# Value weights ahead of query weights, and low halves between the scores

### What is the reference?

```python
proj = h @ w_in[l]
q, kc, vc, kslc, vslc, kwin, vwin, gates, z = jnp.split(proj, splits, axis=-1)
k_cmp = compress(kv(kc), cmp_pe_k[l], cmp_k_w1[l], cmp_k_w2[l])
v_cmp = compress(kv(vc), cmp_pe_v[l], cmp_v_w1[l], cmp_v_w2[l])
o_cmp, o_slc, o_win = nsa_attention(q, k_cmp, v_cmp, heads(kslc), heads(vslc), heads(kwin), heads(vwin), rel_table)
nsa_out = (g[:, :, 0] * o_cmp + g[:, :, 1] * o_slc + g[:, :, 2] * o_win).reshape(B, T, NSA_WIDTH)
pool_out = pool_mixer(z, pool_w[l], pool_scale[l])
mix = jnp.concatenate([nsa_out, pool_out], axis=-1) @ w_out[l]
h = layer_norm(ALPHA * h + mix, ln1_g[l], ln1_b[l])
ffn = peer(h, peer_wq[l], peer_subkeys[l], peer_u[l], peer_v[l])
h = layer_norm(ALPHA * h + ffn, ln2_g[l], ln2_b[l])
```

### What was edited?

The two value units come before the eight query units, in the loads, in both splits and, for the first two blocks of tokens, on TensorE; they get their own places in `c2`. The third block follows the query projection in place of five multiplications that only kept TensorE busy, and the fourth stands between the scores. Four units, in place of none, are issued ahead of the wait for the bias line on its way out, and eight in place of four ahead of the wait for its way back. In the score stage ScalarE and VectorE split one W1 unit ahead of each pair of scores; before, nearly all W1 units were split ahead of the first score.

```diff
-U_QZ = 4
-U_V = U_QZ + KC
-U_W1 = U_V + 2
+U_V = 4
+U_QZ = U_V + 2
+U_W1 = U_QZ + KC
...
# loads
-        load(U_KSLC)
-        load(U_KWIN)
+        for n in range(U_KSLC, U_QZ):
+            load(n)
...
+        for n in range(U_QZ, RAW):
+            load(n)
         sp.wait_ge(frev_sb, 1)
         sp.dma_start(frev_d, frev).then_inc(frev_out, 16)
-        for n in range(U_QZ, U_QZ + KC // 2):
+        for n in range(RAW, U_QZ + KC - 2):
             load(n)
         sp.wait_ge(frev_out, 16)
...
-        for n in range(U_QZ + KC // 2, U_W1):
+        for n in range(U_QZ + KC - 2, U_W1):
             load(n)
# ScalarE
+        for n in range(U_QZ + 4, U_W1):
+            hi(n)
         v_out(0)
-        for s in range(2 * TILES):
-            exp(s)
+        hi(U_W1)
+        act.wait_ge(qz_done, KC)
+        nc.scalar.activation(q_rows[:], bank[Q_BANK][:], ACTF.Copy,
+                             scale=UNSCALE * DH ** -0.5).then_inc(q_evac, 1)
+        hi(U_W1 + 1)
+        act.wait_ge(qT_ps, 1)
+        nc.scalar.copy(q_sb[:].rearrange("p j t -> p (j t)"), bank[QT_BANK][:, 0:R * OWN]).then_inc(qT_evac, 1)
+        for pair in range(TILES):
+            hi(U_W1 + 2 + pair)
+            exp(2 * pair)
+            exp(2 * pair + 1)
+        for n in range(U_W1 + 6, U_OUT):
+            hi(n)
+        v_out(1)
# VectorE
+        lo(U_W1)
         dve.wait_ge(qz_done, KC)
...
-        for n in range(U_W1 + 3, U_W1 + 6):
-            lo(n)
+        lo(U_W1 + 1)
...
         for s in range(2 * TILES):
+            if s % 2 == 0:
+                lo(U_W1 + 2 + s // 2)
             scores(s)
-            if s == TILES - 1:
-                lo(U_W1 + 7)
-            elif s == 2 * TILES - 3:
+            if s == 2 * TILES - 3:
                 rescale(0)
+        lo(U_W1 + 6)
         rescale(1)
+        lo(U_W1 + 7)
# TensorE
+        pe.wait_ge(cmp_evac, 1)
+        values(range(0, 2)).then_inc(v_done, 1)
         pe.wait_ge(small_in, 16 * 4)
...
-        warm(KEEP_WARM[0], *warm_keys)
+        pe.wait_ge(k_evac, 2)
+        values(range(2, 3))
...
-        pe.wait_ge(cmp_evac, 1)
-        values(range(0, 1))
...
-        values(range(1, 2)).then_inc(v_done, 1)
         pe.wait_ge(qT_evac, 1)
         for s in range(2 * TILES):
             if s == TILES:
-                values(range(2, 3))
+                values(range(3, 4)).then_inc(v_done, 1)
...
-        values(range(3, 4), range(0, KC // 2))
...
-        values(range(3, 4), range(KC // 2, KC)).then_inc(v_done, 1)
```

More of the change, by code:

```diff
@@ L260, in parts @@
             s = c1[:, n]
-        elif n < U_V:
+        elif n < U_W1:
             s = c2[:, n - U_QZ]
-        elif n < U_W1:
-            s = c2[:, n - U_V]
         elif n < U_OUT:
@@ L286, in wait_for_place @@
     def wait_for_place(engine, n):
-        if U_V <= n < U_W1:
-            engine.wait_ge(qz_done, n - U_V + 1)
-        elif U_OUT <= n < U_OUT + 4:
+        if U_OUT <= n < U_OUT + 4:
             engine.wait_ge(proj_done, 4)
+        elif U_OUT + 4 <= n < U_OUT + 6:
+            engine.wait_ge(v_done, 2)
         elif U_OUT + 6 <= n < U_WQ:
             engine.wait_ge(frev_out, 16)
-        elif U_WQ <= n < U_WQ + 2:
+        elif U_WQ <= n < U_WQ + 4:
             engine.wait_ge(qz_done, KC)
-        elif U_WQ + 2 <= n < U_WQ + 4:
-            engine.wait_ge(v_done, 2)
         elif U_WQ + 4 <= n < U_WQ + 8:
@@ L502, in v_out @@
                                  bank[V_BANKS[half]][:], ACTF.Copy, scale=UNSCALE).then_inc(v_evac, 1)
-        v_out(0)
-        for s in range(2 * TILES):
-            exp(s)
+        for n in range(U_QZ, U_QZ + 2):
+            hi(n)
+        for br in range(2):
+            act.wait_ge(proj_done, U_KSLC + br + 1)
+            nc.scalar.activation(kT[:, br], bank[U_KSLC + br][:], ACTF.Copy, scale=UNSCALE).then_inc(k_evac, 1)
+            hi(U_QZ + 2 + br)
+        act.wait_ge(gates_ps, 1)
+        nc.scalar.activation(sig[:].rearrange("p b h -> p (b h)"), bank[GATE_BANK][:, 0:3 * HEADS], ACTF.Exp,
+                             scale=-1.0).then_inc(gates_exp, 1)
+        for n in range(U_QZ + 4, U_W1):
+            hi(n)
+        v_out(0)
+        hi(U_W1)
[10 more added lines that the diff above has]
+        for n in range(U_W1 + 6, U_OUT):
+            hi(n)
+        v_out(1)
         copy_pT(0)
@@ L525, in _ @@
                        bank[CMP_KV_BANK][0:N_CMP, 64:64 + GROUPS * DH]).then_inc(l2_evac, 1)
-        v_out(1)
         copy_pT(6)
@@ L661, in _ @@
         cmp_low(1)
-        for n in range(U_QZ, U_V):
+        for n in range(U_QZ, U_W1):
             lo(n)
@@ L675, in gate_rows @@
             nc.vector.tensor_scalar(gsel[:, :, 0], gsel[:, :, 0], row_ok_t[:], None, ALU.mult)
-        for n in range(U_V, U_W1):
-            lo(n)
         gate_rows()
-        for n in range(U_W1, U_W1 + 3):
-            lo(n)
+        lo(U_W1)
         dve.wait_ge(qz_done, KC)
         nc.vector.tensor_scalar(z_rows, bank[Z_BANK][0:ZT], UNSCALE, None, ALU.mult).then_inc(z_evac, 1)
-        for n in range(U_W1 + 3, U_W1 + 6):
-            lo(n)
+        lo(U_W1 + 1)
         dve.wait_ge(zT_ps, 1)
         nc.vector.tensor_copy(zp[:].rearrange("p g t -> p (g t)"), bank[ZT_BANK][:, 0:PG * ZT]).then_inc(zT_evac, 1)
-        lo(U_W1 + 6)
         def scores(s):
@@ L1064, in bias_line @@
             done.then_inc(frev_ps, 1)
-        warm_keys = parts(U_KC)[0][:, 0:P], x_hi[:, 0]
         pe.wait_ge(warm_ready, 1)
@@ L1088, in _, with values @@
                 key(n, c)
+        def values(tokens):
+            pe.wait_ge(lo_done, U_V + 2)
+            for tt in tokens:
+                ps = bank[V_BANKS[tt // 2]][:, (tt % 2) * 256:(tt % 2 + 1) * 256]
+                toks = slice(tt * P, (tt + 1) * P)
+                for c in range(KC):
+                    w = [a[:, (c % 4) * 256:(c % 4 + 1) * 256] for a in parts(U_V + c // 4)]
+                    done = three(ps, (x_hi[:, c, toks], x_lo[:, c, toks]), w, c == 0, c == KC - 1)
+            return done
+        pe.wait_ge(cmp_evac, 1)
+        values(range(0, 2)).then_inc(v_done, 1)
         pe.wait_ge(small_in, 16 * 4)
@@ L1127, in compress @@
             done.then_inc(l1_done, 1)
[L1129 to L1138, removed]
         def scores(s):
@@ L1193, in _ @@
         pe.wait_ge(z_evac, 1)
-        pe.wait_ge(k_evac, 2)
         for g in range(PG):
@@ L1410 @@
     w_v = chunks(np.concatenate([w_in[:, at[n]:at[n] + kv] for n in ("vslc", "vwin")], axis=1))
-    units[U_V:U_W1] = w_v.reshape(P, 2, D).transpose(1, 0, 2)
+    units[U_V:U_QZ] = w_v.reshape(P, 2, D).transpose(1, 0, 2)
     for kv_at, a in enumerate((cmp_k_w1, cmp_v_w1)):
@@ L1415 @@
     q_cols = [hd * DH + d for j in range(R) for hd in (j, j + R) for d in range(DH)]
-    units[U_QZ:U_V] = np.concatenate([w_in[:, q_cols], w_in[:, z0:]], axis=1).reshape(KC, P, D)
+    units[U_QZ:U_W1] = np.concatenate([w_in[:, q_cols], w_in[:, z0:]], axis=1).reshape(KC, P, D)
     for n, c in enumerate(WOUT_CHUNKS):
```

### What did one profiled run look like?

How to read it: one execution, slowest core, us unless ns; L and a number is a source line. 1 busy time by engine, 2 the same in 40 slices (tenths; PEclk the granted TensorE clock), 3 DMA queues, 4 the chain that set the end, 5 groups by cost and what they waited for, 6 DMA issues and landing times.

```text
span 369.2 us, 3392 instructions; the slowest of 8 cores (354.4 to 369.2 us)
## 1 busy us (share of the span) xinstructions
PE 211.5 (57%) x979; PEld 96.8 (26%) x979; DVE 255.9 (69%) x494; ACT 97.6 (26%) x184; POOL 207.4 (56%) x174
## 2 busy tenths in 40 slices
PE   7799389899996699200077530655900552003881
PEld 2245156576864244100011120110400110001120
DVE  3584588726677857988888777873767888775244
ACT  4574567710363319300210020300110310004000
POOL 0000000895148932887777888787888448888700
PEclk9999898855798855555566855555555566555987
DMA  7999999710597731989999999999999989999941
GB/s 173 298 251 237 340 363 294 287 59 0 175 348 185 274 109 15 308 267 318 306 368 414 316 323 332 328 327 309 349 324 338 320 297 280 320 334 324 325 151 28
DMA packets 30689, 98.87 MB, mean 268 GB/s; under 512 B 4261, under 2 KB 5541, under 8 KB 30670
## 3 DMA queue, kind: packets, MB, share of 16 engines
q0 software_dynamic: 18448, 67.12, 55.3%
q1 hardware_dynamic: 12222, 31.53, 27.6%
HBM read 98.09 MB, written 0.28 MB: 266 GB/s over the span
## 4 chain that ended last, share of the span: by engine, by line
DMA 31%; PE 23%; DVE 19%; POOL 12%; issue 7%; SPq 2%; ACT 2%; DVEq 2%; POOLq 1%
POOL ab L1038 12%; DMA ab<-in_v,own 11%; DMA ab<-in_u,own 10%; DMA ab<-in_units 7%; DVE c L905 7%; PE bank L1124 4%; DVE c L615 4%; PE bank L1348 4%; DMA ab<-in_xT 2%; PE bank L1126 2%; PE bank L1177 2%; PE bank L1170 1%; SPq L346 1%; ACT c L590 1%; PE bank L1048 1%
## 5 line engine op out<-in xcount | busy, mean ns | idle before, releaser
L1348 PE MATMUL bank<-ab,c 128*64 128x512 f32 x132 | 54.8, 941 | 122.1 <-ACT c L590 99.8
L1038 POOL DMA_INDIRECT ab<-in_u,own x64 | 81.2, 1268 | 38.3 <-issue 18.0
L905 DVE CUSTOM_DVE_ANT_0 c<-ab,cmp_in 128x1024 f32<-128x1024 f32 x64 | 78.4, 1226 | 24.1 <-DMA ab<-in_u,own 14.4
L1038 POOL DMA_INDIRECT ab<-in_v,own x63 | 75.3, 1195 | 19.2 <-issue 18.6
L615 DVE SCALAR_TENSOR_TENSOR c<-ab,c 128x1024 f16<-128x1024 f32 x36 | 48.2, 1366 | 12.0 <-ACT c L426 11.6
L924 DVE SCALAR_TENSOR_TENSOR c<-ab,own,c 128x1024 f32<-128x1024 f32 x30 | 38.5, 1284 | 23.6 <-DMA ab<-in_v,own 20.9
L1348 PEld LDWEIGHTS bank<-ab,c 128*64 128x64 f32 x132 | 10.5, 188 | 161.1 <-ACT c L590 101.6
L426 ACT ACTIVATE c<-ab 128x1024 f16<-128x1024 f32 x36 | 37.1, 1052 | 16.9 <-DMA ab<-in_units 16.9
L979 POOL TENSOR_TENSOR win_a<-zp 128x316 f32<-128x316 f32 x1 | 0.7, 712 | 63.8 <-DMA iota_t<-in_iota 63.8
L583 ACT ACTIVATE own<-own 128x16 f32<-128x16 f32 x4 | 0.9, 216 | 95.6 <-DVEq L907 95.6
L1124 PE MATMUL bank<-cmp_in,c 128*128 128x130 f16 x64 | 22.5, 411 | 0.0
(11 more groups left out here) (204 smaller groups left out, 376.1 us busy)
## 6 DMA issues: line engine op xcount, KB each, us to landing
ab<-in_units SPq DMA_DIRECT2D x44, 512.0 KB, 10.2
ab<-in_xT SPq DMA_DIRECT2D x8, 256.0 KB, 7.4
ab<-in_v,own POOLq DMA_INDIRECT x65, 10.0
ab<-in_units SPq DMA_DIRECT2D x4, 256.0 KB, 6.0
bias<-bias_line SPq DMA_DIRECT2D x2, 512.0 KB, 13.6
bias<-in_ln SPq DMA_DIRECT2D x2, 512.0 KB, 7.1
ab<-in_u,own POOLq DMA_INDIRECT x64
own<-in_xown SPq DMA_DIRECT2D x1, 576.0 KB, 10.7
```

The costliest lines, as they stand in the source:

```text
L905: nc.vector.tensor_tensor_reduce(out=junk, in0=ab[:, k], in1=h, scale=1.0, scalar=0.0, op0=ALU.mult, op1=ALU.add, accum_out=dot[:, i, k:k ...
L1038: pool.indirect_dma_start(out=ab[:, k], out_offset=None, in_=(u, v)[table], in_offset=bass.IndirectOffsetOnAxis(ap=expert[:, i, k:k + 1], ...
L1348: done = mm(bank[FFN_BANK][rows(half)], diag[:, (n - 1) % DIAGS], ab[:, k, cols], start=n == 1, stop=(i, k) == LAST)
```

### How fast was the old version?

| what | before |
|---|---|
| time, median of 3 | 371.43 us (370.38 to 377.14) |
| span of the profiled execution (slowest core) | 369.2 us |
| its own shortest core | 354.4 us |
| busy PE / DVE / ACT / POOL | 57% / 69% / 26% / 56% |
| chain that ended last: DMA / PE / DVE / POOL | 31% / 23% / 19% / 12% |
| mean clock granted to TensorE, core 6 | 0.674 |

### Faster or slower?

Change in run time: +1.8%.

The changed kernel takes 377.56 us (median of 4 runs, 376.88 to 379.55), the kernel before 371.65 us beside it (median of 4). The ratio is 1.0178 with a 95% interval of 1.0129 to 1.0228: slower by 1.8%, some 6 us. Ratios here leave out executions in which one die ran at a lower granted clock, whereas the medians of the experiments include them, and the profiled execution with the old split order is such a one.

A forecast was written before the change was run, and what follows sets the result against it. Transfers were taken to bind up to about 53 us, the score stage's turns behind that. A first rescale 1.2 us later, less 3.3 us, gave -2.1 us; with half a microsecond from fuller queues, 368.8 us, range 363.5 to 374.0.

The forecast's parts named there:

- The length of a turn: In the score stage, a pair of scores costs 0.72 + 1.06 + 1.23 + 1.3 = 4.3 us.
- the first rescale: Behind the third pair of scores: at 69.3 us instead of 68.07 us, 1.2 us later.
- scores start near 57.0 us instead of 60.35 us, 3.3 us sooner: Query side: last query units and third value block done at 55.5 us, transposes and copies adding about 1.5 us.
- What lies between the first rescale and the first compression product: Given no term of its own; the rest of the chain was to move along unchanged.
- The gain of the fourth value block: Behind the score stage: the block leaves the stretch from 95 to 100 us, giving 3.3 us back.
- With about half a microsecond from fuller queues: A gain of about half a microsecond, added to the sum of -2.1 us.
- strongest way to a slower time: Score stage granted the low clock: value and score products double, pairs take 6 us each, about 375 us in all.
- compressions at the high clock would give several us: The case on the faster side: compressions granted the high clock, worth several us.

### Why was the prediction wrong?

The prediction had 368.8 us, between 363.5 and 374.0 us; measured were 377.56 us. The main cause of the outcome is the alternation of weight splits and score work between ScalarE and VectorE in the score stage: put alone into the kernel before, it gave a ratio of 1.0194 (1.0143 to 1.0246), and with the old split order put back into the changed kernel the ratio was 1.0032 (0.9987 to 1.0077), against 1.0178 for the whole change. ScalarE's next high half stood behind the exponentials of the pair before, VectorE's low half behind that, and the next scores behind the low half, with 1.92 us of idle time on VectorE in each turn. The reductions stretched over 15.6 instead of 7.3 us.

- The length of a turn was right. The prediction saw the loop and gave a pair 4.3 us; the trace shows 4.4 to 4.5 us. Its terms were two reductions, one exponential and the two halves; the chain went over one reduction, two exponentials and the two halves, which comes to nearly the same. It gave the way from the first score to the first rescale 12.3 us instead of 7.7 us, 4.6 us more. On average over the cores it went from 8.0 to 12.9 us, 4.9 us more.
- The step that failed is the gain set against it: "scores start near 57.0 us instead of 60.35 us, 3.3 us sooner". The 57.0 us was nearly right, as the cores after the change start their scores at 56.6 us on average. But 60.35 us was core 6 of one execution, the latest of its eight cores; their mean was 57.1 us. The gain was 0.5 us on average, and 0.2 us from the slowest core to the slowest (60.3 to 60.1 us), since the query projection now ends at 52.0 instead of 47.0 us. So the first rescale came 4.4 us later on average, where 1.2 us were forecast.
- What lies between the first rescale and the first compression product was put at nothing and grew by 1.6 us on average (1.5 to 3.2 us), for two reasons. TensorE's low clock is one, told below: 0.8 us. The other is that the late rescales fall beside GpSimd's splits: the two of the first pair took 2.75 us in the trace of the slowest core, where 0.95 us stood before. The Trainium skill, page "SBUF — State Buffer", section "SBUF: two separate sides", calls the ports that GpSimd and some kinds of VectorE instructions share an exclusive lock, held for a whole instruction by whichever starts first. The trace agrees: the first rescale took 0.49 us from 73.27 us, the second, from 73.67 us, took 2.35 us and ended at 76.02 us, just behind GpSimd's instruction of 73.33 to 75.74 us. That the lock is the reason was not tested by a run.
- The gain of the fourth value block was mis-sized. The prediction gave it 3.3 us. The wait from the end of the last compression product to the compression's second layer did fall from 3.7 to 1.6 us on average, but to the first product with V it fell only from 8.6 to 7.6 us. Before (core 0), VectorE waited for TensorE ahead of its last copy of transposed probabilities:

```profile
95.69 4.33 DVE L615 SCALAR_TENSOR_TENSOR c<-ab,c 128x1024 f16<-128x1024 f32 x3
100.50 0.69 DVE L741 COPY c<-bank 128x512 f32<-128x512 f32 x1 [0.49 <-PE bank L1170]
```

After (core 0), it did not wait, and the copy stood behind three low halves:

```profile
103.76 4.33 DVE L613 SCALAR_TENSOR_TENSOR c<-ab,c 128x1024 f16<-128x1024 f32 x3
108.01 0.68 DVE L734 COPY c<-bank 128x512 f32<-128x512 f32 x1
```

The three low halves take 4.33 us in both, so only the 0.49 us of waiting could be gained ahead of that copy: the limit passed from TensorE to VectorE.

- "With about half a microsecond from fuller queues" had the wrong sign at the start of the score stage. Issued behind four more units, the bias line took 11.9 instead of 3.5 us and held the queue; with the old issue order put back, the first reduction came 1.4 us sooner. The ratio went from 1.0178 to 1.0103 (1.0046 to 1.0160), each against its own runs of the kernel before, and the two intervals overlap (1.0129 to 1.0228 for the first).
- The prediction named the low clock on TensorE as its strongest way to a slower time, with value and score products doubled and pairs of 6 us. The low clock came, but not with that price. On core 6, where the granted clock was 0.50 from 62 to 68 us, the turn from 59.47 to 63.96 us took 4.49 us, as a turn waits for ScalarE and VectorE. What the clock did cost is about the 0.8 us above: the eight transposes behind the first rescale took 1.97 us instead of 1.11 us, on the cores with an undisturbed rescale. The alternation put alone into the kernel before brought the low clock to these transposes on all eight cores; the old split order put back gave all eight the high one again. On the slowest core the clock fell at 69.9 us, late in the score stage.
- The prediction's way to a faster time, "compressions at the high clock would give several us", could not have come either. On core 4 before, the clock stayed high for the first 5.9 us of the compressions, and as many products ran in 4 us at the high clock as at the low one:

```profile
66.00:70.00 4.00, 4.00 (x25) 2.72 (x24) 3.85 (x6) 3.95 (x8) 3.68 (x3) 1.00 0.81 288
72.00:76.00 4.00, 4.00 (x25) 2.82 (x24) 0.00 (x0) 0.00 (x0) 3.85 (x4) 0.50 0.30 115
```

In sum, the first compression product came 6.1 us late (4.4 us at the rescale and 1.6 us behind it), 0.9 us of it came back up to the products with V, and 5.0 us were left where the dot products start.

### What carries over to other kernels?

When one engine's step waits for another's in every turn of a loop, add the whole turn and not the busy time of one engine; making the operand of the next turn before the step that depends on this one takes the wait out (2.36 us a turn instead of 4.4 us). Long turns can cost a third engine too: here TensorE met its next work at the low clock. When a change moves a start, compare means over all cores on both sides, not the slowest core of one profile with an estimate for a typical one. Work that fills an idle stretch is cheap there: the same low halves, moved from the waits for the query side to just in front of the scores, put the first reduction 2.8 us later (63.4 instead of 60.6 us).

### What did the runs show of the hardware?

A small transfer is not quick behind large ones: the 18 KB bias line needed 3.5 us behind the loads of the kernel before and 10.6 us with four more of 512 KB, on average over the cores. The granted clock of TensorE was 0.50 from 70 to 90 us, the level of 1.2 GHz, in a kernel whose TensorE was busy by the profile for all 20 us of it (before, core 0), so this work did not bring the high clock back there; nor is it shown that it would have helped, as 25 compression products ran in 4 us at a granted clock of 1.00 and 25 at 0.50 (before, core 4). Eight transposes of 128x128 float32 took 1.11 us at the high clock and 1.97 us at the low one. One low half took 1.22 us by itself and 2.05 us beside GpSimd's splits.
